# Normed rows of five feed-forward blocks: transposed by a DMA into SBUF instead of by TensorE into PSUM

**Profile.** One profiled execution on the slowest core, in us unless ns is written; L12 is line 12 of the kernel. 1 busy time (PEld: TensorE's weight loads), 2 busy tenths in 40 slices (PEclk: granted clock), 3 DMA queues, 4 the chain that ended last, 5 costly groups with the idle time before them and its releaser, 6 DMA issues.

```text
span 1305.3 us, 24179 instructions; the slowest of 8 cores (1290.5 to 1305.3 us)
## 1 busy us (share of the span) xinstructions
PE 1243.4 (95%) x8221; PEld 711.5 (55%) x8221; DVE 711.7 (55%) x1327; ACT 339.8 (26%) x707; POOL 291.8 (22%) x433
## 2 busy tenths in 40 slices
PE   3899999999999999999999999999999999999997
PEld 2554555654555456546655646556545556565663
DVE  3432346556666556667666334556666764743444
ACT  2121130232333224323333101303323332310112
POOL 2111112222332213223333101113323311311102
PEclk9989999999999999999999999999999998999999
DMA  7897996992354356325548757948853571574652
GB/s 177 161 150 175 182 185 124 190 204 37 53 86 83 54 108 107 65 40 98 89 134 205 181 82 108 163 69 157 161 83 47 95 146 50 123 186 74 112 88 97
DMA packets 50206, 154.28 MB, mean 118 GB/s; under 512 B 6088, under 2 KB 9032, under 8 KB 49800
## 3 DMA queue, kind: packets, MB, share of 16 engines
q0 software_dynamic: 35136, 109.59, 50.7%
q1 hardware_dynamic: 14952, 43.15, 10.2%
HBM read 228.14 MB, written 24.65 MB: 194 GB/s over the span
## 4 chain that ended last, share of the span: by engine, by line
PE 84%; DMA 7%; DVE 4%; issue 3%; ACT 1%; DVEq 0%; POOL 0%; SPq 0%; ACTq 0%; POOLq 0%
PE ps L376 43%; PE ps L395 24%; PE ps L418 7%; PE ps L562 4%; DMA gus<-wgu 4%; PE ps L363 1%; DMA gus<-keep 1%; PE ps L470 1%; DMA xres<-xin 1%; PE ps L552 1%; ACT junk L643 1%; PE ps L412 1%; DMA keep<-gus 1%; DVE th L886 1%; DVE ropeAR L939 1%
## 5 line engine op out<-in xcount | busy, mean ns | idle before, releaser
L376 PE MATMUL ps<-hT,gus 128*128 128x384 bf16 (+1 forms) x4224 | 685.2, 321 | 25.8 <-DMA gus<-wgu 11.4
L376 PEld LDWEIGHTS ps<-hT,gus 128*128 128x128 bf16 x4224 | 411.8, 99 | 277.9 <-issue 49.3
L395 PE MATMUL ps<-wds,hid 128*128 128x512 bf16 (+1 forms) x1540 | 345.7, 379 | 0.0
L674 ACT ACTIVATE th<-ps 128x384 f32<-128x384 f32 (+1 forms) x264 | 125.0, 473 | 600.8 <-PE ps L376 595.1
L886 DVE SCALAR_TENSOR_TENSOR th<-th,ps 128x384 f32<-128x384 f32 (+1 forms) x264 | 140.0, 530 | 253.4 <-ACT th L674 253.2
L395 PEld LDWEIGHTS ps<-wds,hid 128*128 128x128 bf16 (+1 forms) x1540 | 148.8, 99 | 170.9 <-issue 4.2
L904 DVE SCALAR_TENSOR_TENSOR xres<-ps,xres 128x512 f32<-128x512 f32 x140 | 96.6, 690 | 157.6 <-PE ps L395 157.5
L890 DVE TENSOR_TENSOR hid<-ps,th 128x384 bf16<-128x384 f32 (+1 forms) x264 | 141.4, 536 | 44.3 <-PE ps L376 30.4
L1209 POOL TENSOR_TENSOR stat<-stat,mhalf 128x1 f32<-128x1 f32 x121 | 81.7, 676 | 356.8 <-DVE stat L842 356.4
L1198 POOL DMA_DIRECT2D gus<-wgu x110 | 61.9, 563 | 402.5 <-PE ps L376 370.4
L418 PE MATMUL ps<-wreg,hTm 128*128 128x512 bf16 (+1 forms) x552 | 115.0, 351 | 3.1 <-DVE ropeAR L945 3.0
(11 more groups left out here) (103 smaller groups left out, 603.1 us busy)
## 6 DMA issues: line engine op xcount, KB each, us to landing
gus<-wgu POOLq DMA_DIRECT2D x110, 512.0 KB, 6.7
wds<-wd POOLq DMA_DIRECT2D x72, 384.0 KB, 7.2
keep<-gus SPq DMA_DIRECT2D x22, 512.0 KB, 7.1
gus<-keep POOLq DMA_DIRECT2D x22, 512.0 KB, 4.6
xres<-xin SPq DMA_DIRECT2D x18, 512.0 KB, 10.9
yout<-xres SPq DMA_DIRECT2D x17, 512.0 KB, 3.4
wds<-wd POOLq DMA_DIRECT2D x24, 256.0 KB, 6.3
wreg<-win POOLq DMA_DIRECT2D x8, 448.0 KB, 11.7
```

Source lines behind the costliest of these rows:

```text
L376: i = e.matmul(ps[:, b, 0:w], lhsT=gus[q % 3][:, half + kc * 128: half + (kc + 1) * 128], rhs=hT[:, kc, st:st + w], start=(kc == 0), stop= ...
L395: i = e.matmul(ps[0:cols, b, :], lhsT=hid[:, c, j * P:j * P + cols], rhs=wds[m][:, c, :], start=(c == 0), stop=(c == HC - 1))
L674: e.activation(out=th[n % 2][:, 0:w], in_=ps[:, RING_NO["g", n] % 3, 0:w], func=AF.Tanh, scale=0.5).then_inc(S["a_th"], 1)
```

**Old kernel.**

- time before, median of 3: 1310.85 us (1306.54 to 1494.56)
- the profiled execution's own time: 1306.84 us
- its span, slowest core: 1305.3 us (cores 1290.5 to 1305.3)
- granted TensorE clock, mean of a core: 0.988 to 0.995
- PE busy: 1243.4 us (95%)
- DVE busy: 711.7 us (55%)
- ACT, POOL busy: 339.8 us, 291.8 us
- DMA: 154.28 MB moved, mean 118 GB/s

**Computes.**

```python
def _ffn_half(x, g, wg, wu, wd):
    h = _rmsnorm(x, g)
    return x + 0.5 * ((jax.nn.silu(h @ wg) * (h @ wu)) @ wd)

# D_MODEL 1024, D_FF 2816, for prompt (4 x 4096 tokens) and samples (128 x 4 tokens) alike:
hp = _ffn_half(hp, norm_ffn1[l], ffn1_gate[l], ffn1_up[l], ffn1_down[l])
z = _rmsnorm(hp, norm_mix[l]) @ w_in[l]          # q, k, v, u, gv
ya = _swa_prompt(q, k, v, attn_sinks[l])         # sliding-window attention
yg = _gmlp(u, gv, ws, gmlp_b_s[l])               # spatial gating
hp = hp + _out_proj(ya, yg, norm_attn_out[l], norm_gmlp_out[l], w_out[l])
hp = _ffn_half(hp, norm_ffn2[l], ffn2_gate[l], ffn2_up[l], ffn2_down[l])
y_prompt = _rmsnorm(hp, norm_final)
```

**Modification.** For the five later slots the eight transposes of TensorE and their PSUM bank are left out. SP issues one transposing DMA per tile, from `xsp` to the tile's columns of `hT` (29 tiles in all; the slot on group 0 of the second feed-forward has five, the others six). VectorE multiplies these columns by the gains in place, at the start of its step two units later. The wait on the gate/up units before moves from VectorE to SP, and a buffer `xsp` is written again once the DMA two tiles before has landed. The offsets of the tiles in the second down phase become 0, 2, 4, 6, 7, 9 in all slots (five tiles: 2, 4, 6, 7, 9); they were 0, 2, 4, 6, 8, 10 in a phase of twelve units, and 0, 2, 4, 6, 8, 9 in the phase of ten. Slot 0 stays as it was.

```diff
             if s == STAGED:
-                at[s, j] = D1[s - 1] + (0, 2, 4, 6, 8, 9)[i]
+                at[s, j] = D1[s - 1] + (0, 2, 4, 6, 7, 9)[i]
             elif s > 0:
-                at[s, j] = D1[s - 1] + (i * 2 * len(slot_tiles(s - 1))) // len(tiles)
+                at[s, j] = D1[s - 1] + (0, 2, 4, 6, 7, 9)[i + 6 - len(tiles)]
...
-        for s, j in preps(u):          # make_ring: no bank for these tiles any more
-            take_prep(s, j)
...
-            for s, j in preps(u):      # TensorE
-                norm_transpose(s, j)
...
         def prep_scale(s, j):
             n = PREP_NO[s, j]
             e.wait_ge(S["p_rp"], n + 1)
-            if n >= 2:
+            if 2 <= n < GT + 2:
                 e.wait_ge(S["pe_nt"], n - 1)
+            elif n >= GT + 2:
+                e.wait_ge(S[f"d_nt{n % 2}"], 16 * ((n - GT) // 2))
...
         def prep_gain(s, j):
             n = PREP_NO[s, j]
             e.wait_ge(S["pe_nt"], n + 1)
-            if s > 0 and j == slot_tiles(s)[0]:
-                e.wait_ge(S["pe_u"], 2 * NFC * s)
...
+        def prep_gain_in_place(s, j):
+            n = PREP_NO[s, j]
+            rows = hT[:, :, j * P:(j + 1) * P]
+            e.wait_ge(S[f"d_nt{n % 2}"], 16 * ((n - GT) // 2 + 1))
+            e.tensor_tensor(out=rows, in0=rows, in1=gfm[:, 2 * SLOTS[s][0], :].unsqueeze(2).broadcast_to([P, KC, 128]),
                             op=ALU.mult).then_inc(S["v_hT"], 1)
...
+            for s, j in preps(u - 2):  # VectorE, ahead of the rest of its step u
+                prep_gain_in_place(s, j)
...
-            for s, j in preps(u):      # VectorE, at the end of its step u
-                prep_gain(s, j)
...
+        def transpose_rows(s, j):      # SP
+            n = PREP_NO[s, j]
+            e.wait_ge(S["v_xsp"], n + 1)
+            if j == slot_tiles(s)[0]:
+                e.wait_ge(S["pe_u"], 2 * NFC * s)
+            e.dma_start(out=hT[:, :, j * P:(j + 1) * P], in_=xsp[n % 2][:, :], transpose=True).then_inc(S[f"d_nt{n % 2}"], 16)
...
+            for s, j in preps(u):
+                transpose_rows(s, j)
```

More of the change, by code:

```diff
@@ L202 @@
     "d_c0 d_c1 d_gfin d_ck d_cv d_scr d_ld d_gu0 d_gu1 d_gu2 d_wd0 d_wd1 d_win d_wout d_rope0 d_rope1 d_st0 d_st1 d_st2 "
-    "d_keep0 d_keep1 d_keep2 d_okv d_okv2 d_og d_oc v_ident v_setup a_esink pe_bs a_bsamp pe_ws v_wsamp v_ckb a_vaugc pe_ktc a_ktc "
+    "d_nt0 d_nt1 d_keep0 d_keep1 d_keep2 d_okv d_okv2 d_og d_oc v_ident v_setup a_esink pe_bs a_bsamp pe_ws v_wsamp v_ckb a_vaugc pe_ktc a_ktc "
     "a_sq v_msp p_rp v_xsp pe_nt v_hT v_msf p_rf v_fin "
@@ L865, in prep_gain @@
                             in1=gfm[:, 2 * SLOTS[s][0], :].unsqueeze(2).broadcast_to([P, KC, 128]),
+                            op=ALU.mult).then_inc(S["v_hT"], 1)
+        def prep_gain_in_place(s, j):
[3 more added lines that the diff above has]
+            e.tensor_tensor(out=rows, in0=rows, in1=gfm[:, 2 * SLOTS[s][0], :].unsqueeze(2).broadcast_to([P, KC, 128]),
                             op=ALU.mult).then_inc(S["v_hT"], 1)
```

**Predicted.** TensorE bounds the second down phases: 13 us of transpose slots plus most of 3.3 us of waiting, less about 2 us, make 13 to 14; 9 counted after late weights. Predicted 1300 us, range 1289 to 1395.

**Outcome.** The edit cost 0.89% of the run time.

The changed kernel takes 1318.78 us (median of 5, 1316.11 to 1385.91), the kernel before 1308.45 us beside it. The ratio is 1.0089, 95% interval 1.0073 to 1.0104: slower by about 12 us. The forecast was 1300 us.

A forecast was written before the change was run, and what follows sets the result against it.

The forecast's parts named there:

- The gain: Second down phases: taking out 29 transpose slots of 0.45 us saves 13 us, all on TensorE's path.
- the 3.3 us of waiting for `hT`: Last gains no longer come after the last unit, so most of this 3.3 us wait may go too.
- it stays hidden: Transposing DMA, no time known: at up to twice a plain DMA's time it makes no engine wait.
- a margin of two: Landing within some 8 us spares VectorE a wait, within some 12 us TensorE; plain DMAs took 4.5 and 7.1 us.
- The rival I named: Transposing DMAs 8 us each, in series: TensorE loses about 20 us at five boundaries, 1406 us; slower by over 2%: 0.26.
- about 2 us back: Phase of ten units: the last gains still come after its end, giving back about 2 us.
- late weights: Where gate and up weights are hardly ahead of TensorE, some of the 13 to 14 us is lost; 9 counted.

**Why the prediction was wrong.**

The changed kernel was 0.9% slower, about 12 us; the forecast was 8 us faster. With a plain DMA in place of each transposing one (the rows then stand in the wrong order, so only the time counts) it was 4.4 us faster than before: that exchange alone is 16 of the 20 us between forecast and measurement.

**The gain was sized rightly.** A tile's transposes took 0.45 us of TensorE's path, and I counted 13 us for 29 tiles. The down phases before slots 2 to 5 did get shorter by 2.2 to 2.7 us each, 10.3 us together, and with the plain copy the first one did too, from 31.17 to 28.49 us. Only the 3.3 us of waiting for `hT` that I hoped to save for the most part weren't there to save: they belong to slot 0, which the change leaves alone, and stayed.

**The step that failed: "it stays hidden".** For the transposing DMA I took the landings of plain DMAs from SP, 4.5 us for 64 KB and 7.1 us for 512 KB, and a margin of two: 8 us before VectorE waits, 12 before TensorE does. On a quiet queue that was even pessimistic: they land in 3.0 us, the plain copy of the same 256 KB in 2.9. But the first is issued half a microsecond ahead of a 512 KB load of gate/up weights, with a load of `w_in` weights in flight too, and the second 3.8 us later, with the gate/up load still in flight. There they took 14 to 18 us and 11 to 15 us on the eight cores. **This is the main cause: transposing DMAs and weight loads in flight together hold each other up.** The load took 13.8 to 17.3 us on the eight cores where it had taken 9.3 to 10.4 before the change and takes 7.4 to 8.4 beside plain copies, and the DMA engines moved 87 and 69 GB/s over 8 us where they had moved 221 and 207. The margin was smaller than I counted, too: VectorE came to its wait 5.5 us after the issue, not 8. TensorE stopped after 11.8 us, as counted. VectorE stood for 9 us in its wait with the residual adds behind it, TensorE ran out of its three banks and stood for 4.7 us, and afterwards its granted clock was 0.52 for 5 us. The down phase, which should have lost 2.7 us, grew by 6.1.

Two runs pin it. With a plain DMA of the same bytes in the same pieces at the same places the kernel took 0.9966 of the time before, and TensorE had no wait in the down phase ahead of slot 1. With the transposing DMAs kept and only held back until the load had landed, they took 3.3 us, the load 7.2 us, that down phase fell from 37.3 to 30.1 us, and the kernel from 1.0089 to 1.0035. The bytes are the same in all three kernels, so they alone don't explain it. The Trainium skill says in "Advanced Engine Details and Errata", section X-Bar Transpose (TRN2), that "TRN2 transpose DMAs are as fast as regular DMAs". By themselves the trace agrees, 3.0 us beside 2.9; next to weight loads it does not, 16.0 us beside 9.0 for the first of them (medians of the eight cores).

**The rival I named was the wrong one.** I priced a DMA that is slow everywhere, 8 us each, and got 1406 us. By their medians over the cores 14 of the 29 landed in under 5 us, 11 in 5 to 8 us, and four, at two boundaries, in 9.6 to 16 us. A mean price, fast or slow, could not show that; the question was what else is in flight at each issue.

**The term that was mis-sized: "about 2 us back" behind the phase of ten units.** The last gains for slot 3 stand at the start of VectorE's step for the second gate/up unit, so behind its products for the first, which wait for TensorE and ScalarE. TensorE waited 6.0 us there (mean of the cores). With that slot's down weights moved away the last transposes landed in 3 us and 5.1 us of the wait stayed; with a plain copy 5.8 us stayed. With the gains put one step earlier the wait fell to 3.9 us and the phase from 67.5 to 63.6 us. The first cause has its part in this phase too: two transposes landed in 8.6 to 12.6 us beside loads of down weights and in 3.0 to 3.7 us without them, and the plain copy made the phase 4.4 us shorter.

**A term of the right size by another way: late weights.** Of 13 to 14 us I took off 4 to 5 for gate and up weights that are hardly ahead of TensorE. Slot 1's first gate/up phase, the one that waits for them, did grow by 4.4 us, but I had not seen how, so the match is luck. The transposes stand in SP's program ahead of the stores that keep slot 1's first gate/up weights and wait there for VectorE's rows, so these stores moved from 32 to 21 us ahead of this phase to 4 to 2 us ahead of it (medians of the cores). The first load issued in the phase took 9.8 us instead of 6.5, and TensorE's wait for such loads went from 2.2 to 4.3 us. With the plain copy the stores are as late, the load took 9.2 us, and the phase grew by 2.0 us. With TensorE's transposes back in slots 1 and 3 the stores were early, the load took 6.4 us, and the phase was 1.7 us shorter than before. With the transposes held back the stores are late and the phase grew by 4.1 us, but the load took only 7.3 us: there TensorE also waited 2.9 us for a bank that VectorE holds, and the load was issued 4 us later than before. No run moves the stores alone, so this cause is read from the traces and not shown.

**What stays open.** In one run the length of that phase differs by up to 5 us between cores. How much a transposing DMA loses depends on more than one load beside it. Ahead of slot 4 one is issued half a microsecond ahead of a gate/up load too, with no load of `w_in` weights in flight, and landed in 6.1 to 8.8 us (the plain copy in 3.1 to 4.5); ahead of slot 1 in 14 to 18. All the weight loads of the crowded places cast from f32 to bf16; ahead of slot 5 the load beside it doesn't cast, and there it took 4.6 to 6.5 us and the plain copy 3.2 to 5.5. Whether the cast matters no run separates. Why the two kinds of DMA hold each other up the runs don't show either, only that they do. With TensorE's transposes back in slots 1 and 3 the kernel took 0.9974 of the time before, 3.4 us, though the other three down phases stayed 7.6 us shorter: the mean core gained 6.5 us, the slowest less.

**What to carry to other kernels.**

Before work is moved from an engine to a DMA, list what else the DMA engines carry at each place of issue: a price from a quiet stretch, or a mean, says nothing about the crowded ones. When a DMA lands late next to another, try to issue it later: here a wait that delayed the issue by 7.7 us brought the landing 4.9 us forward. Look too at what stands behind a new DMA in the in-order program that issues it: the stores behind the transposes came 19 to 28 us later, counted from the phase that they precede. And a wait that is put in front of an in-order engine's regular work should be placed by what stands before it in that engine's program, not by when its data comes.

**What the runs showed of the hardware.**

- A transposing DMA of 128 x 1024 bf16 from SBUF to SBUF landed in 3.0 us on a quiet queue, a plain one in 256-byte pieces in 2.9 us.
- Overlapping weight loads from HBM (f32 cast to bf16, issued by GpSimd), the transposing one took up to 18 us in the changed kernel, the plain one in the same places up to 9.3 us; a 512 KB load took 13.8 to 17.3 us beside the one and 7.4 to 8.4 us beside the other. The DMA busy share read 1.41 and 1.22 at 87 and 69 GB/s, so a full busy share didn't mean bytes.
- After 4.7 us without matmuls TensorE's granted clock was 0.52 over the next 5 us, then 1.00 again.
